# Branch A attention in steps of one key head, with three score banks and three accumulator banks

**Profile.** One profiled execution on the slowest core, in us unless ns is written; L12 is line 12 of the kernel. 1 busy time (PEld: TensorE's weight loads), 2 busy tenths in 40 slices (PEclk: granted clock), 3 DMA queues, 4 the chain that ended last, 5 costly groups with the idle time before them and its releaser, 6 DMA issues.

```text
span 2629.6 us, 46679 instructions; the slowest of 8 cores (2621.8 to 2629.6 us)
## 1 busy us (share of the span) xinstructions
PE 2479.1 (94%) x17944; PEld 1302.7 (50%) x17944; DVE 1035.1 (39%) x1815; ACT 910.6 (35%) x1198; POOL 297.8 (11%) x356
## 2 busy tenths in 40 slices
PE   3889999999999999999988899998999999999998
PEld 1456567654444444444434566676444444444443
DVE  1554433424445323232265443333444462322316
ACT  2446665442224310101143566645222252011012
POOL 3402010000002110000130100100000120000002
PEclk9999999999999999999999999999999999999999
DMA  9304322203224542433431111121122332222213
GB/s 212 55 16 73 63 36 52 42 13 46 40 42 121 81 81 44 69 65 65 89 113 30 17 18 19 30 58 25 28 45 37 75 103 41 41 38 36 46 26 129
DMA packets 66534, 148.35 MB, mean 56 GB/s; under 512 B 6592, under 2 KB 19456, under 8 KB 64272
## 3 DMA queue, kind: packets, MB, share of 16 engines
q0 software_dynamic: 55712, 99.76, 24.0%
q1 hardware_dynamic: 10608, 45.61, 5.0%
HBM read 228.12 MB, written 16.97 MB: 93 GB/s over the span
## 4 chain that ended last, share of the span: by engine, by line
PE 87%; DVE 4%; issue 3%; DMA 3%; ACT 2%; POOL 0%; DVEq 0%; ACTq 0%; POOLq 0%
PE ps L674 74%; PE ps L673 13%; DVE sb_OTM L1072 2%; DMA sb_WS<-win 1%; ACT sb_PT L916 1%; DMA sb_WS<-wada 1%; DVE sb_RCP L1066 1%; DVE sb_W L1009 0%; DVE sb_XT L974 0%; DVE sb_TMPF L983 0%; DVE sb_W L1007 0%; ACT sb_HT L894 0%; DVE sb_XT L1110 0%; DMA sb_WS<-wfi 0%; DVE sb_RCP L1062 0%
## 5 line engine op out<-in xcount | busy, mean ns | idle before, releaser
L674 PE MATMUL ps<-sb_HT,sb_WS 128*128 128x512 bf16 (+1 forms) x5760 | 1324.3, 382 | 24.8 <-DMA sb_WS<-win 10.3
L674 PEld LDWEIGHTS ps<-sb_HT,sb_WS 128*128 128x128 bf16 (+1 forms) x5760 | 554.2, 98 | 682.2 <-issue 54.3
L916 ACT ACTIVATE sb_PT<-ps 128x1024 bf16<-128x1024 f32 x454 | 459.6, 1024 | 381.8 <-PE ps L673 376.5
L674 PE MATMUL ps<-sb_W,sb_WS 128*128 128x512 bf16 x1920 | 418.0, 379 | 0.6 <-DVE sb_W L1117 0.6
L941 ACT ACTIVATE sb_TMPF<-ps 128x512 f32<-128x512 f32 x176 | 104.7, 597 | 696.0 <-PE ps L674 696.0
L1117 DVE TENSOR_TENSOR sb_W<-ps,sb_TMPF 128x512 bf16<-128x512 f32 x176 | 121.4, 691 | 484.5 <-PE ps L674 472.0
L674 PEld LDWEIGHTS ps<-sb_W,sb_WS 128*128 128x128 bf16 x1920 | 187.5, 98 | 226.7 <-issue 1.6
L673 PE MATMUL ps<-sb_W 128*128 128x512 bf16 (+3 forms) x1212 | 295.6, 334 | 0.0
L673 PE MATMUL ps<-sb_W,sb_PT 128*128 128x65 bf16 x3792 | 207.5, 193 | 69.9 <-DVE sb_OTM L1072 34.9
L673 PEld LDWEIGHTS ps<-sb_W,sb_PT 128*128 128x128 bf16 x3792 | 173.3, 97 | 174.8 <-issue 121.3
L1110 DVE SCALAR_TENSOR_TENSOR sb_XT<-ps,sb_modT,sb_XT 128x512 f32<-128x512 f32 x256 | 186.4, 748 | 154.1 <-PE ps L674 153.5
(11 more groups left out here) (76 smaller groups left out, 1304.9 us busy)
## 6 DMA issues: line engine op xcount, KB each, us to landing
sb_WS<-wada POOLq DMA_DIRECT2D x48, 512.0 KB, 8.7
sb_WS<-wfi POOLq DMA_DIRECT2D x44, 512.0 KB, 5.3
sb_WS<-wmg POOLq DMA_DIRECT2D x48, 384.0 KB, 4.9
sb_XT<-x SPq DMA_DIRECT2D x8, 2048.0 KB, 17.6
sb_WS<-win POOLq DMA_DIRECT2D x60, 256.0 KB, 4.6
sb_WS<-wfo POOLq DMA_DIRECT2D x24, 512.0 KB, 5.3
xs<-sb_XT SPq DMA_DIRECT2D x4, 2048.0 KB, 6.3
sb_XT<-xs SPq DMA_DIRECT2D x4, 2048.0 KB, 17.2
```

Of the source, the lines that this page charges most:

```text
L674: return e.matmul(o, lhsT=l_, rhs=r_, start=st, stop=sp)
L916: i = e.activation(out=PTF[:, pp * 1024:(pp + 1) * 1024], in_=PSA[:, base * GS:(base + 2) * GS], func=AF.Exp)
```

**Timings so far.**

- time, median of 3 runs: 2633.5 us (2631.29 to 2636.08)
- the profiled execution: its time / span of its slowest core: 2631.45 us / 2629.6 us
- TensorE busy: 2479.1 us, 94%
- VectorE / ScalarE / GpSimd busy: 1035.1 / 910.6 / 297.8 us
- branch A, layer 0, 118 to 199 us: TensorE / VectorE / ScalarE busy, granted clock: 68.13 / 42.05 / 41.59 us, 0.98
- branch A, layer 1, 1401 to 1482 us: the same: 68.63 / 41.64 / 39.05 us, 0.98

**Reference program.**

```python
def sliding_window_sink_attention(q, k, v, sinks):      # 8 query heads, 2 key heads
    ...                                                 # band: 2 previous chunks of 64 and the own one
    scores = jnp.einsum('bnqkgd,bnskd->bnkgqs', qc, kb) * (dh ** -0.5)
    scores = jnp.where(valid, scores + alibi, NEG_INF)
    probs = jax.nn.softmax(jnp.concatenate([scores, sink_col], axis=-1), axis=-1)[..., :-1]
    out = jnp.einsum('bnkgqs,bnskd->bnqkgd', probs, vb)

def hybrid_mixer(...):
    proj = jnp.einsum('bsd,de->bse', h, w_in)
    o_a, o_b, o_c = ...                                 # A, forgetting attention B, chunked attention C
    y = jnp.einsum('bskw,kwd->bskd', stack(o_a, o_b, o_c), w_branch)
    return jnp.einsum('bsd,de->bse', sum(sigmoid(gates) * y), w_out)
```

**Modification.** A step is now one key head of one (query tile, key tile): a tile does its first key head's steps, then its second's. The score takes one of banks 0 to 2 in turn, the accumulator of each key head of each tile one of banks 3 to 5 in turn. In branch A values come two (half-sized) steps behind their scores and the turn one step later than before; the exponential is 512 wide where it was 1024. Branches B and C keep their banks and their lag of one step.

```diff
     def values(self):
-        if self.held is None:
-            return
-        v = self.held
-        self.held = None
+        v = self.held.pop(0)
         self.put(v)
         for half in v.ends:
-            self.put(Norm(v.gid, v.stage, v.l, half, v.bn[half]))
+            self.put(Norm(v.gid, v.stage, v.l, half, v.acc[half], v.bn[half]))
         if 1 in v.ends:
-            self.pend.append([False, True, v])
+            self.pend.append([False] * (2 if v.stage == "A" else 1) + [True, v])
...
-    def run_steps(self, steps, filler, total):
+    def run_steps(self, steps, filler, total, lag=1):
...
             self.put(score)
             self.settle()
-            if i == 0:
+            while self.held and (i == 0 or len(self.held) > lag):
                 self.values()
...
-            self.values()
-            self.held = values
+            if len(self.held) == lag:
+                self.values()
+            self.held.append(values)
...
     def a_steps(self, l):
         steps = []
         for m in range(NT):
-            gid, bn = self.group()
+            gid = self.gid
+            self.gid += 1
             js = [m] if m == 0 else [m - 1, m]
-            for j in js:
-                sid, *banks = self.step()
-                steps.append((Score(sid, "A", l, 0, 0, 0, m // 4, m, GS, ((j, 0, 0, 0),), *banks),
-                              Values(sid, "A", l, 0, 0, 0, m // 4, m, ((j, 0, 0, 3),), gid, j == js[0], bn,
-                                     (0, 1) if j == m else ())))
-                self.a_last = sid
+            accs, bns = [], []
+            for hh in range(2):
+                accs.append(3 + self.turn("a acc", 3))
+                bns.append(self.bank(accs[hh]))
+                for j in js:
+                    sid = self.sid
+                    self.sid += 1
+                    b = self.turn("a score", 3)
+                    steps.append((Score(sid, "A", l, hh, 0, 0, m // 4, m, GS, ((j, 0, 0, 0),), b, self.bank(b), 0),
+                                  Values(sid, "A", l, hh, 0, 0, m // 4, m, ((j, 0, 0, 3),), gid, j == js[0], tuple(accs),
+                                         tuple(bns), (hh,) if j == m else ())))
+                    self.a_last = sid
         return steps
...
-            self.run_steps(self.a_steps(l), self.a_filler(l), 104)
+            self.run_steps(self.a_steps(l), self.a_filler(l), 104, 2)
...
-                    for hh in range(2):
-                        mm(e, PS[base + hh][:, 0:GS], identb[:, :], alibi[:, it.m - j, hh * 4:hh * 4 + 4, :], True, False, True)
-                    for hh in range(2):
-                        i = mm(e, PS[base + hh][:, 0:GS], KA[hh][:, tl(j)], QA[:, :, tl(it.m)], False, True, True)
+                    mm(e, PS[base], identb[:, :], alibi[:, it.m - j, it.p * 4:it.p * 4 + 4, :], True, False)
+                    i = mm(e, PS[base], KA[it.p][:, tl(j)], QA[:, :, tl(it.m)], False, True)
...
-                if it.w == GS:
+                if it.stage == "A":
+                    i = e.activation(out=PTF[:, pp * 1024:pp * 1024 + GS], in_=PS[base], func=AF.Exp)
+                elif it.w == GS:
                     i = e.activation(out=PTF[:, pp * 1024:(pp + 1) * 1024], in_=PSA[:, base * GS:(base + 2) * GS], func=AF.Exp)
```

More of the change, by code:

```diff
@@ L60 @@
 Score = namedtuple("Score", "sid stage l p n s g m w parts base bn0 bn1")
-Values = namedtuple("Values", "sid stage l p n s g m parts gid first bn ends")
-Norm = namedtuple("Norm", "gid stage l half bn")
+Values = namedtuple("Values", "sid stage l p n s g m parts gid first acc bn ends")
+Norm = namedtuple("Norm", "gid stage l half acc bn")
 Turn = namedtuple("Turn", "gid stage l p g m bank bn")
@@ L82, in __init__ @@
         self.gid = 0
-        self.held = None
+        self.held = []
         self.pend = []
@@ L278, in flush @@
     def flush(self):
-        self.values()
+        while self.held:
+            self.values()
         while self.pend:
             self.settle()
-    def run_steps(self, steps, filler, total):
+    def run_steps(self, steps, filler, total, lag=1):
         n = len(steps)
@@ L317, in group @@
         self.gid += 1
-        return self.gid - 1, (self.bank(4), self.bank(5))
+        return self.gid - 1, (4, 5), (self.bank(4), self.bank(5))
     def a_steps(self, l):
@@ L337, in pair_steps @@
         for g in range(NG):
-            gid, bn = self.group()
+            gid, acc, bn = self.group()
             d = [4 * g + r for r in range(4)]
@@ L357, in pair_steps @@
                 steps.append((Score(sid, stage, l, p, n, s, g, 0, off, tuple(parts), *banks),
-                              Values(sid, stage, l, p, n, s, g, 0, tuple(parts), gid, k == 0, bn, ends)))
+                              Values(sid, stage, l, p, n, s, g, 0, tuple(parts), gid, k == 0, acc, bn, ends)))
         return steps
@@ L611, in build @@
     VA = RR[:, AO + 12288:AO + 14400].rearrange("p (a c) -> p a c", c=66)
-    ACV = [PSA[:, (4 + h) * GS:(4 + h) * GS + 264].rearrange("p (a c) -> p a c", c=66) for h in range(2)]
+    ACV = [PSA[:, b * GS:b * GS + 264].rearrange("p (a c) -> p a c", c=66) for b in range(8)]
     MG = RR[:, 0:16384].rearrange("p (c t) -> p c t", c=8)
@@ L742, in tensor @@
                 bank(base, it.bn0)
-                bank(base + 1, it.bn1)
+                if it.stage != "A":
+                    bank(base + 1, it.bn1)
                 if it.stage == "A":
@@ L790, in tensor @@
                 pp = (it.sid % 4) * 1024
+                heads = [it.p] if it.stage == "A" else [0, 1]
                 for (j, off, m0, m1) in it.parts:
@@ L798, in tensor @@
                     for k in range(m1 - m0 + 1):
-                        for hh in range(2):
+                        for hh in heads:
                             qt = m0 + k - 4 * it.g
@@ L803, in tensor @@
                             if half not in begun:
-                                bank(4 + half, it.bn[half])
-                            o = pp + hh * GS + off + k * 128
-                            i = mm(e, ACV[half][:, a, 0:65], PTF[:, o:o + 128], v[:, 2 * j + hh, 0:65],
+                                bank(it.acc[half], it.bn[half])
+                            o = pp + (0 if it.stage == "A" else hh * GS) + off + k * 128
+                            i = mm(e, ACV[it.acc[half]][:, a, 0:65], PTF[:, o:o + 128], v[:, 2 * j + hh, 0:65],
                                    half not in begun, True, True)
@@ L920, in scalar @@
                                      func=AF.Exp)
-                i.then_inc(*s_exp.up(("exp", it.sid), ("bank", base, it.bn0), ("bank", base + 1, it.bn1)))
+                keys = [("exp", it.sid), ("bank", base, it.bn0)]
+                if it.stage != "A":
+                    keys.append(("bank", base + 1, it.bn1))
+                i.then_inc(*s_exp.up(*keys))
             elif t is Turn and it.stage != "B":
@@ L1055, in vector @@
                 ring = it.gid % 2
-                den = ACV[it.half][:, :, 64]
+                den = ACV[it.acc][:, :, 64]
                 rcp = RCP[:, ring, it.half, :]
@@ L1071, in vector @@
                 o = o[:, it.half::2, :] if it.stage == "A" else o[:, 4 * it.half:4 * it.half + 4, :]
-                e.tensor_tensor(out=o, in0=ACV[it.half][:, :, 0:64], in1=rcp.unsqueeze(2).to_broadcast([128, 4, 64]),
-                                op=ALU.mult).then_inc(*s_nrm.up(("normed", it.gid, it.half), ("bank", 4 + it.half, it.bn)))
+                e.tensor_tensor(out=o, in0=ACV[it.acc][:, :, 0:64], in1=rcp.unsqueeze(2).to_broadcast([128, 4, 64]),
+                                op=ALU.mult).then_inc(*s_nrm.up(("normed", it.gid, it.half), ("bank", it.acc, it.bn)))
             elif t is Turn and it.stage == "B":
```

**Effect.** Change in run time: -1.1%.

The changed kernel takes 2605.7 us (median of 4 runs, 2603.5 to 2607.2). Its ratio to the kernel before is 0.9893, 95% interval 0.9874 to 0.9913: about 28 us faster.

A forecast was written before the change was run, and what follows sets the result against it. TensorE was taken to bound both branch A stretches, though not full there. Of 25.7 us of accumulator waits about 20 to 22 would return: 2633.5 - 20.5 = 2613 us, range 2606 to 2625.

The forecast's parts named there:

- Its bank comes back only three heads later: Branch A accumulators: a head's norm starts when that head is done, its bank is needed some 7 us later, ending TensorE's wait.
- Values two half steps behind leave the exponential about 2.4 us, which covers it: Branch A, three single score banks: values two half steps behind their scores give the exponential about 2.4 us, enough time.
- 25.7 us of waits, of which about 20 to 22 back: Branch A, both layers: TensorE waits 25.7 us for accumulator banks; 20 to 22 return, the rest becomes short filler-bank waits.
- a little clock may come back: Branch A stretches: TensorE's granted clock, 0.98 before the change, may rise a little; no us were given for it.
- The rival: Branch A filler: 12 projection groups and 16 transposes a layer each wait 0.6 us, 34 us; 2642 us; slower 0.05.

**Why the prediction was right, and where its reasons were not.**

The direction, and that the gain lies in branch A's accumulator wait, were right: branch A gave 25.9 us of the 26.7 us by which the mean span fell. The main cause is the stagger of the two heads' norms: each head's norm runs under the other head's matmuls, and the next tile no longer stands for it. With only the head steps the kernel took 2606.4 us against 2605.7 for the whole change, and with the first head's norm held back behind the second's, on two banks, it took 2637 us, no faster than before (2633.5). The forecast of 2613 us, a gain of 20.5, was about 7 us too cautious; the time lies 0.3 us below the low end of the range, 2606.

- "Its bank comes back only three heads later", that is, the third accumulator bank, was the step that failed as a reason. The third bank brought nothing: with two, 2604.1 us and branch A the same to the tenth. A head's norm needs about 1 us from its last value to the end of the divide where VectorE is free, 2.5 us where it isn't (values done at 147.09, divide at 149.60). Two banks already give it the other head's two steps and the score and filler of the next, 2.9 us there (147.09 to 149.96, when the next tile's first values start). The third bank paid only with the norms held back, where it brought the kernel from 2637 down to 2614 us.
- "Values two half steps behind leave the exponential about 2.4 us, which covers it" is true but gives the lag a need that it hardly has. With values one step behind, the exponential was waited for twice in layer 0, 1.0 us in all, branch A grew by 1.5 and 0.8 us, and the mean span by 2.7 us: a tenth of the gain.
- "25.7 us of waits, of which about 20 to 22 back": in branch A on one core the named waits fell from 25.1 to 7.2 us (the other 0.6 lay behind its end), so 17.9 came back, less than forecast. Of the 7.2 us that are left 3.0 are for the filler banks, as expected; 2.4 are turns that wait for a norm and 1.8 the exponential, and neither was named.
- The undersized term was "a little clock may come back", which the sum put at nothing. TensorE's busy time fell by 4.0 us in layer 0 (66.22 to 62.24) and 3.9 in layer 1 (66.14 to 62.24) with the same matmuls, and this is what made the gain larger than forecast. Part is the clock. In layer 1 one core of the kernel before had the same 12.9 us of waits as another, but a granted clock of 1.00, not 0.98 (the first of the two rows below; columns: stretch; its length; busy us of PE, PEld, DVE, ACT, POOL with instructions; granted clock; DMA share; GB/s): its branch A took 77.8 us and 64.74 us of busy time, the other's 79.2 and 66.14. That makes 1.4 us a layer; the granted clock in branch A after the change is 1.00.

```profile
1399.20:1477.00 77.80, 64.74 (x651) 36.83 (x648) 40.95 (x123) 39.34 (x47) 2.12 (x4) 1.00 0.14 23
1404.00:1483.20 79.20, 66.14 (x649) 37.44 (x647) 40.88 (x123) 39.36 (x47) 2.12 (x4) 0.98 0.13 21
```

The other part is how a wait is priced. In the timeline of the kernel before, one value matmul starts at 160.91 and the next seven at 161.78:

```profile
160.91 0.19 PE L673 MATMUL ps<-sb_W,sb_PT 128*128 128x65 bf16 x1
161.78 0.38 PE L673 MATMUL ps<-sb_W,sb_PT 128*128 128x65 bf16 x7 [0.69 <-DVE sb_OTM L1072]
```

That is 0.87 us for a start that otherwise comes each 0.03 us ((0.38 - 0.19) / 6 within the group of seven). The row says 0.69, because the lone matmul's 0.19 us count as busy. So each such wait hides about 0.15 us in busy time (0.87 - 0.69 - 0.03); with 8 named waits a layer in place of 16 and 17 that is an estimated 1.2 to 1.4 us. This and the clock make some 2.7 us of the 4 a layer; the rest is not accounted for.

The Trainium skill ("TensorE: Matmul & The Clock Gate", sections "Single matmul latency" and "Back-to-back issue gap") gives a lone matmul a fixed latency beside its columns, which a stream hides. The figures of these sections of the Trainium skill make, as an estimate for 65 columns at the full clock, 193 ns alone and 30 ns from start to start. The starts in this trace agree (0.03 us apart in the stream); the 0.193 us mean of a value matmul does too, but the profile models the ends, so that is no separate proof.

- The rival, waits for the two filler banks of 34 us, did not come: waits of the filler for projection copies are 1.5 us a layer.

**What to carry to other kernels.**

When a matmul waits for an accumulator that another engine has to drain, compare two times: from the last write to the end of the drain, with what may stand ahead in that engine's queue, and from the last write to the next need of the bank. Before looking for another bank, see whether the parts of a tile can end one after the other, so that each drain runs under another part's matmuls; here that alone brought 22 of the 26 us, and banks taken from the scores only moved the wait. Price the wait from one matmul's start to the next, not from the idle row alone.

**What the runs showed of the hardware.**

The kernels with accumulator waits lost clock as well. Core 5 of the kernel before, in three parts of branch A, layer 0; columns: stretch; its length; busy us of PE, PEld, DVE, ACT, POOL with instructions; granted clock of TensorE (1.00 is 2.4 GHz); DMA share; GB/s.

```profile
117.30:145.70 28.40, 25.30 (x227) 12.39 (x223) 15.32 (x45) 15.73 (x19) 1.98 (x3) 1.00 0.44 67
145.70:152.70 7.00, 4.94 (x25) 2.23 (x25) 2.49 (x9) 2.49 (x3) 0.17 (x1) 0.76 0.48 77
152.70:195.80 43.10, 35.99 (x401) 22.71 (x400) 23.21 (x71) 21.14 (x26) 0.56 (x1) 1.00 0.06 11
```

And TensorE in the middle part:

```profile
144.69 0.59 PE L673 MATMUL ps<-sb_alibi,sb_identb 128*128 128x512 bf16 x2
...
148.11 0.19 PE L673 MATMUL ps<-sb_W,sb_PT 128*128 128x65 bf16 x1 [1.33 <-DVE sb_RCP L1062]
148.99 0.38 PE L673 MATMUL ps<-sb_W,sb_PT 128*128 128x65 bf16 x7 [0.69 <-DVE sb_OTM L1072]
149.20 1.02 PE L673 MATMUL ps<-sb_alibi,sb_identb 128*128 128x512 bf16 x2
```

After two waits close together, 1.33 and 0.69 us, the clock falls from 2.4 to 1.2 GHz (granted clock 0.50 from 149.3 to 152.6 us), and the same pair of matmuls takes 1.02 in place of 0.59 us. All eight cores of the kernel before show such a stretch in layer 0 and seven in layer 1; with both heads' norms held to the tile's end and two accumulator banks it comes back on all eight in layer 0, and in the changed kernel no core shows one in branch A. Idle time alone does not bring it: with four accumulator banks and one score pair, TensorE of core 5 waited as long in layer 0 (12.9 us, the longest wait 1.1), and its granted clock stayed 1.00. What exactly tips the clock is not shown. The Trainium skill ("TensorE: Matmul & The Clock Gate", section "HAM oscillation — how this bites in real kernels") tells of such re-throttling from gaps in which TensorE waits for DMA; this case's trace shows it after waits on VectorE of 1.33 and 0.69 us.
